# First attention: score products over 128 rows with a zeroed half of the query, in place of 64-row products

**Trace summary.** One profiled execution on the slowest core, in us unless ns is written; L12 is line 12 of the kernel. 1 busy time (PEld: TensorE's weight loads), 2 busy tenths in 40 slices (PEclk: granted clock), 3 DMA queues, 4 the chain that ended last, 5 costly groups with the idle time before them and its releaser, 6 DMA issues.

```text
span 1761.7 us, 22908 instructions
## 1 busy us (share of the span) xinstructions
PE 1738.3 (99%) x8528; PEld 1299.7 (74%) x8528; DVE 925.7 (53%) x1350; ACT 585.1 (33%) x1095; POOL 749.1 (43%) x623
## 2 busy tenths in 40 slices
PE   9999999999999999999999999999999999999999
PEld 6888887777887544443588877777788888888887
DVE  4220886565863244333561688887867744314431
ACT  2323454546233111111231345554452322222220
POOL 4454443344541000000341677666834644445542
PEclk9999999999999999999999999999999999999999
DMA  6322232224353899999731522222254333333321
GB/s 220 106 83 96 85 95 90 73 90 143 120 156 125 314 381 373 386 404 384 292 113 50 178 94 72 73 73 73 90 207 147 96 98 98 99 97 99 96 84 48
DMA packets 82935, 264.25 MB, mean 150 GB/s; under 512 B 9360, under 2 KB 10384, under 8 KB 82832
## 3 DMA queue, kind: packets, MB, share of 16 engines
q1 hardware_dynamic: 64608, 230.31, 38.4%
q10 hardware_dynamic: 15920, 28.32, 4.5%
q0 software_dynamic: 2304, 4.20, 0.7%
HBM read 249.16 MB, written 17.83 MB: 152 GB/s over the span
## 4 chain that ended last, share of the span: by engine, by line
PE 94%; DVE 4%; DMA 1%; ACT 1%; issue 0%; SPq 0%; ACTq 0%; DVEq 0%
PE psum L657 90%; PE psum L1448 1%; PE psum L1063 1%; DMA more<-stream 1%; DVE area L2220 1%; PE psum L789 1%; DVE area L2279 0%; DVE area_r L2163 0%; DVE root L2204 0%; DMA area<-xT 0%; PE psum L1171 0%; DVE area L2814 0%; DVE area_r L2162 0%; ACT area L1640 0%; PE psum L969 0%
## 5 line engine op out<-in xcount | busy, mean ns | idle before, releaser
L657 PE MATMUL psum<-area_r,ring_hi 128*128 128x512 f32 x3104 | 972.0, 394 | 5.5 <-ACT root L1640 4.7
L532 POOL TENSOR_TENSOR ring_lo<-ring,ring_hi 128x512 fp32r<-128x512 f32 x420 | 567.1, 1372 | 761.0 <-ACT ring_hi L1640 755.1
L657 PEld LDWEIGHTS psum<-area_r,ring_hi 128*128 128x128 f32 x3104 | 575.9, 188 | 129.8 <-issue 15.3
L657 PE MATMUL psum<-area_r,ring_lo 128*128 128x512 f32 x1552 | 606.0, 390 | 0.0
L1640 ACT ACTIVATE ring_hi<-ring 128x1024 fp32r<-128x1024 f32 x210 | 221.6, 1058 | 524.5 <-PE psum L657 495.3
L657 PEld LDWEIGHTS psum<-area_r,ring_lo 128*128 128x128 f32 x1552 | 291.6, 188 | 62.2
L1640 ACT ACTIVATE area<-psum 128x512 f32<-128x512 f32 (+3 forms) x230 | 111.3, 512 | 209.8 <-PE psum L789 60.4
L657 PE MATMUL psum<-ring,area 128*64 128x512 f32 (+1 forms) x464 | 130.2, 600 | 1.7 <-issue 1.7
L657 PE MATMUL psum<-area 128*64 128x128 f32 (+8 forms) x880 | 115.6, 342 | 2.3 <-DVE area L2205 0.8
L588 POOL DMA_INDIRECT area<-tokens,idx x16 | 16.1, 1007 | 195.9 <-DVE idx L2529 150.5
L2163 DVE TENSOR_TENSOR area_r<-area,area_r 128x512 fp32r<-128x512 f32 x74 | 94.7, 1280 | 2.5
(11 more groups left out here) (253 smaller groups left out, 1591.8 us busy)
## 6 DMA issues: line engine op xcount, KB each, us to landing
ring<-stream SPq DMA_DIRECT2D x320, 512.0 KB, 3.7
more<-stream SPq DMA_DIRECT2D x48, 1024.0 KB, 8.3
gates<-root ACTq DMA_DIRECT2D x24, 256.0 KB, 2.0
area<-gates SPq DMA_DIRECT2D x24, 256.0 KB, 5.3
gates<-area ACTq DMA_DIRECT2D x20, 256.0 KB, 4.2
area<-gates ACTq DMA_DIRECT2D x20, 256.0 KB, 5.2
area<-xT SPq DMA_DIRECT2D x8, 256.0 KB, 4.4
area<-xT ACTq DMA_DIRECT2D x8, 256.0 KB, 3.2
```

What stands on the lines that cost most here:

```text
L532: ins = nc.gpsimd.tensor_tensor(ring_lo[:, c % RS, n], ring[:, c % R, n], ring_hi[:, c % RS, n].bitcast(F32), ALU.subtract)
L657: return nc.tensor.matmul(out, lhsT, rhs, start=first, stop=last)
```

**Timings so far.**

| | before |
|---|---|
| time, median of 3 runs | 1763.51 us (1762.9 to 1764.14) |
| the profiled execution: its time | 1763.37 us |
| its span | 1761.7 us |
| granted TensorE clock over the span | 0.996 |
| TensorE matmul busy | 1738.3 us (99%) |
| VectorE busy | 925.7 us (53%) |
| ScalarE busy | 585.1 us (33%) |
| GpSimd busy | 749.1 us (43%) |
| chain that ended last, TensorE's share | 94% |

**Task.**

```python
# q, k: (batch, 8 heads, 2 maps, 512 tokens, 64)
sc = jnp.einsum('bhcqd,bhckd->bhcqk', qb, k) * scale      # qb: 128 queries
sc = jnp.where(dist >= 0, sc - slopes * abs(dist), -jnp.inf)
p = jax.nn.softmax(sc, axis=-1)
a = p[:, :, 0] - lam * p[:, :, 1]
out = jnp.einsum('bhqk,bhkd->bhqd', a, v)
```

**Change tried.** The score products of both maps read all 128 partitions of the key tile. For map 0 the query is the head's own tile, whose partitions 64 to 127 have been overwritten with zeros; for map 1 it is a second tile (`pad`, two of them in turn), whose partitions 0 to 63 are zero and whose partitions 64 to 127 hold map 1. ScalarE makes both with two copies of 64 partitions a head: for heads 0 and 1 while the queries and keys are being made, for each later head h in the second unit of head h - 1. VectorE clears partitions 0 to 63 of both pads once, ahead of the query and key stage. TensorE waits for the copies at the first unit of each head. The tile `row` that the pads lie in is free by then. Some semaphores are shared to make room for the new one; this concerns a part of the program that is not executed with these inputs.

```diff
+        pad = [row[:, 512 * x:512 * x + 512] for x in range(2)]
...
             if kind == "diff":
-                s = slice(64 * m, 64 * m + 64)
-                return area[s, Q + h, P * i:P * i + P], area[s, K + h, 0:n], n
+                q = pad[h % 2] if m else tile(Q + h)
+                return q[:, P * i:P * i + P], tile(K + h)[:, 0:n], n
...
                         h, i = units[u]
+                        if kind == "diff" and i == 0:
+                            pe.wait_ge(S("q_pad"), 2 * h + 2)
...
-            def attention(kind, fill=None):
+            def attention(kind, fill=None, behind=None):
...
+                    if behind is not None:
+                        behind(u)
                     if 2 <= u < len(units) + 2:
...
-            normed("qk", qk_entries())
+            def halves(h):
+
+                if h >= 2:
+                    act.wait_ge(S("ds"), 2 * NT * (h - 1))
+                else:
+                    act.wait_ge(S("hdout"), HB["qk"] + h + 1)
+                A(pad[h % 2][64:128, :], tile(Q + h)[64:128, :], ACT.Copy).then_inc(S("q_pad"), 1)
+                act.wait_ge(S("q_pad"), 2 * h + 1)
+                A(tile(Q + h)[64:128, :], pad[h % 2][0:64, :], ACT.Copy).then_inc(S("q_pad"), 1)
+
+            def first_halves(j):
+
+                if j in (5, 7):
+                    halves((j - 5) // 2)
+
+            def next_halves(u):
+
+                if u % NT == 1 and 2 <= u // NT + 1 < HEADS1:
+                    halves(u // NT + 1)
+
+            normed("qk", qk_entries(), between=first_halves)
...
-            attention("diff", fill=gate1)
+            attention("diff", fill=gate1, behind=next_halves)
...
+            link(V.memset(row[0:64, 0:1024], 0.0))
             normed("qk", qk_entries(), lambda j, to: tile(to))
```

More of the change, by code:

```diff
@@ L285, in block_program @@
                      "gate_raw", "gate_kept0", "gate_kept1", "g_act", "x_added", "lg_mm", "rt_max", "rt_exp", "rt_out",
-                     "ct_dram_ok", "cb_in", "fb_silu", "fb_c", "fb_hid", "fb_y", "fb_add", "merged",
+                     "ct_dram_ok", "cb_in", "q_pad", "fb_c", "fb_hid", "fb_y", "fb_add", "merged",
                      "pos_mm", "consts2", "flag_ok", "x1_sq", "xg", "xt_t", "xt_out", "tok_kept", "sq_sum", "rt_root",
@@ L1947, in dense @@
                             act.wait_ge(S("fb_hid"), g * (EPG * FE) + (max(FE * n + f - 1, 0) + 1))
-                            A(root[:, f, :], psum[:, 4 * (n % 2) + 2 * f, :], ACT.Silu).then_inc(S("fb_silu"), 1)
+                            A(root[:, f, :], psum[:, 4 * (n % 2) + 2 * f, :], ACT.Silu).then_inc(S("sp_silu"), 1)
                 preload(ACT.Sqrt, 5)
@@ L2657, in dense @@
                                     q = FE * n + f + 1
-                                    dve.wait_ge(S("fb_silu"), g * (EPG * FE) + q)
+                                    dve.wait_ge(S("sp_silu"), g * (EPG * FE) + q)
                                     V.tensor_tensor(root[:, f, :], root[:, f, :], tile(CBT + n), ALU.mult).then_inc(
```

**Predicted.** The prediction took TensorE to bound the stage: score products rise from 2.96 to 4.48 us a head, 12.2 us for eight heads, less about 1.5 us taken back, giving 1774.2 us, range 1770 to 1778 us.

**Outcome.** About level: a run takes 0.33% more time than it did.

| | before | after |
|---|---|---|
| time, median of 7 runs | 1763.51 us (1761.24 to 1766.09) | 1769.14 us (1768.39 to 1773.21) |
| ratio to before, 95% interval | | 1.0033 [1.0023, 1.0043] |
| span of the profiled execution | 1761.7 us | 1767.5 us |
| TensorE matmul busy | 1738.3 us | 1744.0 us |
| one head of the first attention | 19.34 us | 19.92 us |

The change costs 5.6 us by the medians, 4.1 to 7.6 us by the interval. The forecast had the direction, but 10.7 us.

The account below looks back on a forecast made before the run.

Parts of the forecast that it names:

- TensorE bounds the stage, and the copies are hidden: First attention: TensorE busy all 19.34 us a head; ScalarE's two copies, some 1.3 us a head, fit its idle half.
- The 64-row pair overlaps, and full rows lose that: Score products of both maps: four 64-row instructions of 512 columns take 1.06 us by overlapping; with 128 rows that goes.
- Four full-row instructions of 512 columns take 1.73 us: Score products after the change, longest units: 0.433 us for each full-row instruction, so four need 1.73 us.
- A part of the cost of changing row shapes may sit behind the pair, so about 1.5 us are taken back: Slope products behind the score pair: part of the shape-change cost may sit there, so about 1.5 us come off the sum.
- The pair's own 0.19 us above streaming: Score products before, 512 columns: the pair's 1.06 us is 0.19 us above two full-rate instructions.
- 128 columns cost 0.145 us an instruction, as weight loading keeps it above scale: Full-row score products of the shortest units: 20.6 / 142 = 0.145 us each, held above scale by weight loading.
- The rival of a faster kernel: Score and slope products: full rows hide weight loads, halves gain nothing from overlap; 0.2 us a unit back, about 1757 us; faster 0.04.

**Why the prediction was right in direction and wrong in size.**

The main cause of the slower time is TensorE's lost overlap. The two maps' score products had run at once in the two halves of the array; over all rows they follow each other. This adds 0.21 to 0.22 us for each 128 keys of a unit, 17 us over the 32 units. With both maps forced into the same half of the rows, and the number, length and order of the products as before, the kernel took 1781.45 us beside 1765.04 us for the kernel before, and a head grew from 19.34 to 21.47 us, 17 us for eight. The change gives 12.5 us of that back, because a group of 64-row products between full-row ones costs a fixed 0.39 us, and no such group is left: with both maps in the same rows the kernel was 12.3 us slower than the changed one, which streams just as much. With the order of score and slope products changed so that there were two such groups a unit, a head took another 1.47 us; the same reordering with all products over full rows left it at 19.91 us. The net by the heads is 8 x 0.58 = 4.6 us, inside the measured 4.1 to 7.6 us.

- TensorE bounds the stage, and the copies are hidden: right. With the copies, the clearing and the waits but 64-row products the kernel took 1763.51 us, ratio to the kernel before 0.9997, and the head 19.35 us.
- The 64-row pair overlaps, and full rows lose that: right. In the kernel with the copies and 64-row products, both maps' first score instructions start at the same 269.50 us, and their four instructions take 1.06 us in place of 4 x 0.433 = 1.73 us.
- Four full-row instructions of 512 columns take 1.73 us: right. After the change four of them and two slope products take 2.18 us, where streaming gives 2.19 us.
- A part of the cost of changing row shapes may sit behind the pair, so about 1.5 us are taken back: this is the step that failed, a term of the sum that was sized too small. The pair's own 0.19 us above streaming was counted. Beside it, 0.09 us ahead of the pair and 0.11 us in the slope products behind it go away in each unit, 0.2 us x 32 = 6.4 us in place of 1.5 us. That is 4.9 us of the miss. The slope products' rows before already showed it: 256 columns took 0.43 us, from 266.59 to the next group's start at 267.02 us, for two instructions that stream in 0.23 us.
- 128 columns cost 0.145 us an instruction, as weight loading keeps it above scale: wrong. After the change four instructions of 128 columns take 0.45 us to the next start, 0.11 us each, which is to scale: a quarter of 0.433 us is 0.108 us. The 0.145 us was busy time over count, and busy time counts the end of a pipelined instruction in which the next already runs. At 0.108 us the four need 0.15 us less a head, 1.2 us in all. With both corrections the sum is 10.7 - 4.9 - 1.2 = 4.6 us. The terms are rounded, so that it meets the heads' 4.6 us to the tenth is in part luck.
- The rival of a faster kernel, in which full-row instructions follow each other without any change of shape: its mechanism is real and worth 12.5 us, but it stood there together with "the halves gain nothing from overlap", which is false. It wins only in the short units: the one of 128 keys became 0.15 us shorter, the one of 256 keys stayed even.

What is not settled: what makes up the 0.39 us. The slope product's weights are seen to be loaded only when that product starts, while in the changed kernel they load behind running products; what holds them back no run shows.

The heads give 4.6 us, the two traces differ by 5.8 us. The 1.2 us between them are the sum of -1.4 us at the start (a granted clock of 0.84 before and 0.91 after in the first 20 us), -0.2 us at the edges of the attention, and some 2.8 us behind it, of which about 1.0 us lies where the clock fell to 0.63 and 0.52 after the change only, and about 1.0 us behind one slow subtraction on VectorE. None of these was tested apart. Among runs with the same granted clock over the whole run, 0.996, ten of the kernel before average 1764.85 us and nine of the two full-row kernels 1769.07 us: 4.2 us, near the heads' 4.6 us.

**What to carry to other kernels.**

Two products of 64 rows in different halves of TensorE's array run at the same time, so padding them to 128 rows doubled their streaming; but each group of them between full-row products costs about 0.39 us here. In this kernel the two are even at about 256 columns of plain float32: below that, pad; above it, keep the halves. Splitting the group in two cost the fixed price twice, so 64-row products are better kept together; gathering more of them into one group than here was not run. To price a change of shape, compare from the last ordinary product ahead of the group to the first behind it, and take start-to-start times rather than busy time over count.

**What the runs showed of the hardware.**

- The fixed cost of a group of 64-row products did not depend on its length: 0.39, 0.41, 0.38 and 0.38 us for 128, 256, 384 and 512 columns. Two groups cost 0.78 us.
- Changing more often between plain float32 and rounded float32 products over full rows cost nothing: the reordered full-row kernel had 19.91 us a head, the other 19.92 us.
- Full-row instructions of 512 columns with a new set of weights each followed every 0.433 us with no gap for the loads; those of 128 columns every 0.11 us.
- A subtraction of 8x512 on VectorE took 0.68 us in one trace and 1.67 us in another, where GpSimd was already at work when it began; whether that is the reason was not tested.
- The time of one kernel followed the granted clock over the run: the full-row kernel with the changed order took 1766.36 to 1767.47 us in its three runs at 0.998, and 1770.6 and 1771.98 us in its two at 0.994.
